# Gated feed-forward of a decoder step: the first convolution tap on ScalarE, and tiles evicted in pairs

## What was changed

The first tap with the bias is computed by ScalarE (`first_tap`) from the evicted tile, and VectorE does taps 1 and 2 only. VectorE's order in a pass becomes: two evictions, the taps of both, the gating product, the third eviction, the first pair's low part, the fourth eviction, then the second pair's taps, product and low part. ScalarE's order has the first taps between the weight splits.

```diff
+                    def first_tap(i, j):
+                        act.wait_ge(sm["tile_read"], i * 4 + (t0 + at + j + 1))
+                        o = j % 2 * FT + f0 + j // 2
+                        tap = par[:, bass.ds(i * 2 + (PCOL["ffn_dw_w"] + 3 * l * 2 * FT + o), 1)]
+                        bias = par[:, bass.ds(i * 2 + (PCOL["ffn_dw_b"] + l * 2 * FT + o), 1)]
+                        rd = raw[:, j, 2 + SEQ:RAW].rearrange("p (b t) -> p b t", b=DB)
+                        f(cv[:, j, 0:SEQ], raw[:, j, 0:SEQ], ACT.Identity, scale=tap, bias=bias)
+                        f(cv[:, j, SEQ:T].rearrange("p (b t) -> p b t", b=DB), rd[:, :, 0:DS], ACT.Identity, scale=tap, bias=bias)\
+                            .then_inc(w["tap_ready"], 1)
+
                     def iteration(i, n_hi):
                         w_hi(l, at + AHEAD, i, n_hi)
+                        first_tap(i, 0)
                         w_hi(l, at + 1 + AHEAD, i, n_hi)
+                        first_tap(i, 1)
                         gate(i, 0)
                         w_hi(l, at + 2 + AHEAD, i, n_hi)
                         hid_high(i, 0)
+                        first_tap(i, 2)
                         w_hi(l, at + 3 + AHEAD, i, n_hi)
+                        first_tap(i, 3)
                         gate(i, 1)
                         hid_high(i, 1)
...
-                per = 4 * 5
+                per = 4 * 3
...
+                    def taken(i, j):
+                        dve.wait_ge(sm["tile_full"], i * 4 + (t0 + at + j + 1))
+                        dve.wait_ge(w["hist_ready"], i * 4 + (2 * f0 + j + 1))
...  (the three multiplies out of PSUM as before)
+                            .then_inc(sm["tile_read"], 1)
+
+                    def convolved(i, j):
...
+                        dve.wait_ge(w["tap_ready"], i * 4 + (2 * f0 + j + 1))
+                        for n in (1, 2):
+                            if n == 2:
+                                dve.wait_ge(chain, i * per + (f0 // 2 * per + 3 * j + 2))
...
+                            v.scalar_tensor_tensor(cv[:, j, 0:SEQ], rp[:, n:n + SEQ], tap, cv[:, j, 0:SEQ], ALU.mult, ALU.add).then_inc(chain, 1)
+                            ins = v.scalar_tensor_tensor(cd, rd[:, :, n:n + DS], tap, cd, ALU.mult, ALU.add)
+                            ins.then_inc(chain if n == 1 else w["conv_ready"], 1)
...
-                                v.tensor_scalar(cv[:, j, 0:SEQ], rp[:, 0:SEQ], tap(0), bias, ALU.mult, ALU.add).then_inc(chain, 1)
-                                v.tensor_scalar(cd, rd[:, :, 0:DS], tap(0), bias, ALU.mult, ALU.add).then_inc(chain, 1)
...
+                        taken(i, 0)
+                        taken(i, 1)
+                        convolved(i, 0)
+                        convolved(i, 1)
+                        gated(i, 0)
+                        taken(i, 2)
+                        hid_low(i, 0)
+                        taken(i, 3)
+                        convolved(i, 2)
+                        convolved(i, 3)
+                        gated(i, 1)
+                        hid_low(i, 1)
```

More of the change, by code:

```diff
@@ L331, in build @@
         FF = [{n: sem(f"{n}{l}") for n in ("raw_ready", "hist_ready", "conv_ready", "gate_ready", "hid_ready",
-                                           "tails", "no_hist", "cvd", "w_hi", "w_lo",
+                                           "tails", "no_hist", "cvd", "tap_ready", "w_hi", "w_lo",
                                            "h_hi", "h_lo", "hid32_ready", "hid_hi", "hid_lo")} for l in range(2)]
@@ L1958, in ffn @@
                     f0 = 2 * m0
-                    with dve.Fori(0, m1 - m0) as i:
[L1960 to L1982, removed]
-                                v.tensor_scalar(cv[:, j, 0:SEQ], rp[:, 0:SEQ], tap(0), bias, ALU.mult, ALU.add).then_inc(chain, 1)
-                                v.tensor_scalar(cd, rd[:, :, 0:DS], tap(0), bias, ALU.mult, ALU.add).then_inc(chain, 1)
[L1985 to L1999, removed]
@@ new lines, in taken @@
+                    def taken(i, j):
+                        dve.wait_ge(sm["tile_full"], i * 4 + (t0 + at + j + 1))
+                        dve.wait_ge(w["hist_ready"], i * 4 + (2 * f0 + j + 1))
+                        s = tset(t0 + j)
+                        v.tensor_tensor(raw[:, j, 2:2 + HALF], ps[:, s:s + HALF], tmp[:, 2, 0:HALF], ALU.mult)
+                        v.tensor_tensor(raw[:, j, 2 + HALF:2 + SEQ], ps[:, s + 512:s + 512 + SEQ - HALF], tmp[:, 2, HALF:SEQ], ALU.mult)
+                        v.tensor_tensor(raw[:, j, 2 + SEQ:RAW].rearrange("p (b t) -> p b t", b=DB)[:, :, 2:2 + DS],
+                                        ps[:, s + 512 + SEQ - HALF:s + 512 + HALF].rearrange("p (b t) -> p b t", b=DB),
+                                        tmp[:, 2, SEQ:T].rearrange("p (b t) -> p b t", b=DB), ALU.mult)\
+                            .then_inc(sm["tile_read"], 1)
@@ new lines, in convolved @@
+                    def convolved(i, j):
+                        q, z = j // 2, j % 2
+                        rp = raw[:, j, 0:2 + SEQ]
+                        rd = raw[:, j, 2 + SEQ:RAW].rearrange("p (b t) -> p b t", b=DB)
+                        cd = cv[:, j, SEQ:T].rearrange("p (b t) -> p b t", b=DB)
+                        dve.wait_ge(w["tap_ready"], i * 4 + (2 * f0 + j + 1))
+                        for n in (1, 2):
+                            if n == 2:
+                                dve.wait_ge(chain, i * per + (f0 // 2 * per + 3 * j + 2))
+                            o = PCOL["ffn_dw_w"] + (3 * l + n) * 2 * FT + z * FT + f0 + q
+                            tap = par[:, bass.ds(i * 2 + o, 1)]
+                            v.scalar_tensor_tensor(cv[:, j, 0:SEQ], rp[:, n:n + SEQ], tap, cv[:, j, 0:SEQ], ALU.mult, ALU.add).then_inc(chain, 1)
+                            ins = v.scalar_tensor_tensor(cd, rd[:, :, n:n + DS], tap, cd, ALU.mult, ALU.add)
+                            ins.then_inc(chain if n == 1 else w["conv_ready"], 1)
@@ new lines, in gated, with hid_low @@
+                    def gated(i, q):
+                        dve.wait_ge(w["gate_ready"], i * 2 + (f0 + q + 1))
+                        dve.wait_ge(w["conv_ready"], i * 4 + (2 * f0 + 2 * q + 2))
+                        dve.wait_ge(chain, i * per + (f0 // 2 * per + 6 * q + 6))
+                        v.tensor_tensor(cv[:, 2 * q, :], cv[:, 2 * q, :], cv[:, 2 * q + 1, :], ALU.mult)\
+                            .then_inc(w["hid32_ready"], 1)
+                    def hid_low(i, q):
+                        dve.wait_ge(w["hid_hi"], i * 2 + (f0 + q + 1))
+                        v.tensor_tensor(hidsplit[:, 1, bass.ds(i * 2 + (f0 + q) % KT, 1), :], cv[:, 2 * q:2 * q + 1, :],
+                                        hidsplit[:, 0, bass.ds(i * 2 + (f0 + q) % KT, 1), :].bitcast(F32), ALU.subtract)\
+                            .then_inc(w["hid_lo"], 1)
```

## What the kernel has to compute

```python
def _conv_ffn(x, buf, w_in, dw_w, dw_b, w_out):
    h, new_buf = _causal_dwconv(x @ w_in, buf, dw_w, dw_b)   # depthwise, width 3
    g, u = jnp.split(h, 2, axis=-1)
    return (jax.nn.silu(g) * u) @ w_out, new_buf
...
h = _rmsnorm(x, p['norm_gain'][i, 2])
f, fb = _conv_ffn(h, st_ffn[i], p['ffn_w_in'][i], p['ffn_dw_w'][i], p['ffn_dw_b'][i], p['ffn_w_out'][i])
x = x + _rmsnorm(f, p['norm_gain'][i, 3])
```

## Baseline

| | |
|---|---|
| median of 3 runs | 1886.91 us (1879.47 to 1888.04) |
| profiled execution | 1889.22 us, span 1887.4 us |
| TensorE matmul busy | 1776.4 us (94%) |
| VectorE busy | 1146.8 us (61%) |
| ScalarE busy | 528.3 us (28%) |
| GpSimd busy | 557.8 us (30%) |
| chain that ended last | PE 76%, DVE 13%, issue 7%, ACT 2% |
| first tap, prompt tokens (L1983) | 88 x 956 ns on VectorE |
| first tap, decode tokens (L1984) | 566 ns on VectorE (mean of 22 between 900 and 1250 us) |
| other taps, prompt tokens (L1987) | 176 x 924 ns on VectorE |

### Profiler output for the unedited kernel

One profiled execution on the slowest core, in us unless ns is written; L12 is line 12 of the kernel. 1 busy time (PEld: TensorE's weight loads), 2 busy tenths in 40 slices (PEclk: granted clock), 3 DMA queues, 4 the chain that ended last, 5 costly groups with the idle time before them and its releaser, 6 DMA issues.

```text
span 1887.4 us, 43797 instructions
## 1 busy us (share of the span) xinstructions
PE 1776.4 (94%) x18719; PEld 1604.9 (85%) x18719; DVE 1146.8 (61%) x1909; ACT 528.3 (28%) x899; POOL 557.8 (30%) x527
## 2 busy tenths in 40 slices
PE   6999998999989979999999998999797989999998
PEld 5777778988986769999999996774597989999998
DVE  6248426556555048866838456999408884857735
ACT  2036221222323133222222223002444222222213
POOL 0000001112113144445444444002044454444433
PEclk8999999999998989999999998999898999999999
DMA  5211200000001421223232231213021223232222
GB/s 164 78 34 56 74 1 15 4 15 15 4 14 47 108 62 46 83 73 102 61 107 78 85 95 51 68 42 93 7 63 45 68 67 103 71 95 86 61 83 76
DMA packets 228846, 117.89 MB, mean 62 GB/s; under 512 B 26337, under 2 KB 226489, under 8 KB 228537
## 3 DMA queue, kind: packets, MB, share of 16 engines
q1 hardware_dynamic: 227291, 115.01, 21.5%
q10 hardware_dynamic: 1390, 0.44, 0.1%
HBM read 109.48 MB, written 6.67 MB: 62 GB/s over the span
## 4 chain that ended last, share of the span: by engine, by line
PE 76%; DVE 13%; issue 7%; ACT 2%; DVEq 1%; DMA 1%; SPq 0%; ACTq 0%; POOL 0%
PE ps L930 36%; PE ps L548 19%; PE ps L713 13%; PE ps L644 4%; PE ps L1087 2%; DVE arena L1800 1%; DVE arena L1984 1%; DVE tmp L1579 1%; DVE arena L1988 1%; DVE x L1605 1%; PE ps L559 1%; DVE arena L1802 1%; PE ps L1097 1%; DVE arena L1967 1%; DVE arena L1993 1%
## 5 line engine op out<-in xcount | busy, mean ns | idle before, releaser
L930 PE MATMUL ps<-hsplit,wsplit 128*128 128x288 f32 x4608 | 628.7, 299 | 38.0 <-DVE hsplit L1609 21.7
L930 PEld LDWEIGHTS ps<-hsplit,wsplit 128*128 128x128 f32 x4608 | 624.3, 191 | 41.5 <-issue 27.0
L2162 POOL TENSOR_TENSOR wsplit<-arena,wsplit 128x1024 fp32r<-128x1024 f32 (+2 forms) x152 | 324.1, 2137 | 314.8 <-ACT wsplit L1380 314.0
L548 PE MATMUL ps<-arena 128*128 128x288 f32 x1344 | 329.8, 407 | 2.1 <-DMA arena<-rwkv_wk 1.4
L548 PEld LDWEIGHTS ps<-arena 128*128 128x128 f32 x1344 | 254.2, 190 | 76.5 <-ACT arena L1211 4.1
L930 PE MATMUL ps<-hidsplit,wsplit 128*128 128x288 f32 x2112 | 288.4, 298 | 7.1 <-DVE arena L1969 5.7
L930 PEld LDWEIGHTS ps<-hidsplit,wsplit 128*128 128x128 f32 x2112 | 285.2, 191 | 8.4 <-DVE arena L1969 6.4
L713 PE MATMUL ps<-arena 64*64 64x64 f32 (+2 forms) x7008 | 269.4, 230 | 22.4 <-DVE arena L1800 13.1
L713 PEld LDWEIGHTS ps<-arena 64*64 64x64 f32 x7008 | 241.2, 138 | 42.5 <-DVE arena L1800 18.0
L1380 ACT ACTIVATE wsplit<-arena 128x1024 fp32r<-128x1024 f32 (+2 forms) x152 | 142.2, 945 | 294.5 <-PE ps L930 215.7
L1987 DVE SCALAR_TENSOR_TENSOR arena<-arena,par 128x512 f32<-128x512 f32 x176 | 162.5, 924 | 23.3 <-DVE arena L1984 6.2
(11 more groups left out here) (234 smaller groups left out, 1725.5 us busy)
## 6 DMA issues: line engine op xcount, KB each, us to landing
arena<-ffn_w_in SPq DMA_DIRECT2D x88, 512.0 KB, 3.9
arena<-ffn_w_out SPq DMA_DIRECT2D x48, 384.0 KB, 3.5
arena<-conv_w_in SPq DMA_DIRECT2D x16, 512.0 KB, 4.0
arena<-rwkv_wk SPq DMA_DIRECT2D x8, 512.0 KB, 7.3
arena<-rwkv_wr SPq DMA_DIRECT2D x8, 512.0 KB, 4.0
arena<-rwkv_wv SPq DMA_DIRECT2D x8, 512.0 KB, 4.1
arena<-rwkv_wo SPq DMA_DIRECT2D x8, 512.0 KB, 4.4
arena<-ffn_w_out SPq DMA_DIRECT2D x16, 256.0 KB, 2.7
```

Of the source, the lines that this page charges most:

```text
L548: ins = pe.matmul(ps[0:m, o:o + HALF], lhs, rhs[:, HALF * z:HALF * z + HALF], start=st, stop=sp)
L930: ins = pe.matmul(ps[:, s + 512 * z:s + 512 * z + HALF], lhs(u, i), rhs[:, v, j, HALF * z:HALF * z + HALF], start=i == 0 and n == 0, stop= ...
L2162: p.tensor_tensor(wsplit[:, at % 4, 1, 0:nf], ring[:, at % 2, 0:nf], wsplit[:, at % 4, 0, 0:nf].bitcast(F32), ALU.subtract)\
```

## A guess before measuring

TensorE was taken to bound the feed-forward, except at each layer's start, where VectorE does. 1886.9 us - 22 recovered + 1 at the layers' ends, less 1 us of gain for leftover stalls: 1867 us, range 1861 to 1875.

## Measured

Run time went down by 1.0%.

The changed kernel takes 1868.86 us (median of 6 runs, 1863.48 to 1870.64); the kernel before, run beside it, 1888.91 us (6 runs, 1879.47 to 1890.23). The ratio is 0.9899, 95% interval 0.9883 to 0.9915: faster by 1.0%, or 20.05 us between the medians.

What follows compares the result with a forecast made beforehand.

Steps and rivals of the forecast that it cites:

- The bottleneck and the gain to be had: First four loop passes of each feed-forward layer: VectorE sets the end; 22.2 us lost together, nearly all recoverable; later passes gain nothing.
- stalls left over: First pass after the change: 1 us of stalls was expected to remain, taken off the gain.
- What the gain was put down to: Early passes: first tap leaving VectorE saves 0.956 + 0.566 us and some 0.2 us of gap a tile, 6.9 us a pass.
- The length of the pass: VectorE's pass of four tiles in the early passes: from 28.7 us to about 20.8 us, under TensorE's 25.6 us.
- The first pair's low part behind the third eviction: VectorE's new order in a pass: hides the 1.0 us wait before the first low part.
- The end of the layer: Last pair's low part comes some 0.3 us later at a layer's end; with the pause, 1 us for both layers.
- The strongest case against: Weight splits late in ScalarE's queue: each of 22 passes could lose 0.9 us, ending at 1897 us; slower overall given 0.02.
- ScalarE's own load: ScalarE takes on about 3.5 us a pass, at 28% busy.

## Afterwards

### Why the prediction was right, and where its steps missed

**The cause.** At the start of each feed-forward layer VectorE was slower than TensorE. TensorE makes the four tiles of a loop pass in 25.6 us (76.80 us for three passes); VectorE needed 28.7 us in the second and the third of its four passes there, its waits included, and it begins with three finished tiles in front of it. In four passes TensorE so lost 10.8 us in the first layer and 11.4 us in the second. The change brought VectorE's pass to 23.8 us and the loss to 0.2 us. Six kernels that do the same work in other places and orders show that the loss goes with this length, waits included. The pass is the second of the four in the second layer; the third is within 0.4 us of it, the fourth is shorter in every kernel (24.9 us before), so the excess, four times what the pass has over 25.6 us, is a measure and no exact sum:

| kernel | VectorE's pass | excess | measured loss, layer 1 and 2 |
|---|---|---|---|
| first tap on ScalarE, old order | 29.3 us | 14.7 us | 17.1 and 15.6 us |
| before | 28.7 us | 12.4 us | 10.8 and 11.4 us |
| new order, first tap on VectorE | 27.1 us | 6.0 us | 3.5 and 5.0 us |
| change, third tile's taps before the fourth eviction | 26.0 us | 1.6 us | 1.9 and 1.9 us |
| change, low part not delayed | 25.4 us | none | 0.2 and 0.2 us |
| the change | 23.8 us | none | 0.2 and 0.2 us |

The loss is the length of the stretch less 124.0 us, 930 matmuls at TensorE's undisturbed pace. It holds more than waits: behind some of the pauses the granted clock of TensorE fell, which cost about 1.5 us each time, once in each layer before the change, three times in the first and twice in the second with the first tap on ScalarE and the old order, and once, in the second layer only, with the new order and the first tap on VectorE (hence 3.5 us and 5.0). In the kernel before and in the one with the first tap on ScalarE and the old order, no wait of VectorE from its first eviction to the end of these passes was for TensorE, so VectorE was not being held up by the engine that it holds up.

**The bottleneck and the gain to be had** were read rightly: 22.2 us of loss in the first passes of both layers, nothing to gain in the later ones. 21.8 us came back, and the later groups of 576 matmuls take 76.96 us before and after. The time fell by 20.05 us where 20 were forecast. That so round an agreement came out is partly luck: 1 us of the gain was taken off for stalls left over, where 0.4 us stayed, while the layers' ends cost 2.2 us in place of 1. The forecast of 1867 us itself is 1.9 us under the 1868.9 measured, as it was counted from 1886.9 us, and the kernel before has a median of 1888.9 us over six runs. Of the 22.2 us, 15.5 us were waits for evictions and weight splits; that the rest was mostly slower matmuls behind the 2.86 us pause was misread: these are about 3 of 6.7 us, and the greater part is some 0.25 us at each of the twelve pauses, which the list of waits leaves out. Not all four passes need 28.7 us either: only the second and the third do.

**What the gain was put down to** was only half of it. The prediction had the pass fall because the first tap leaves VectorE, and counted the new order for 1.0 us of a hidden wait. The hand-over from ScalarE had no term at all. With the tap moved and the old order kept the kernel took 1896.6 us against 1889.3 us, slower by 0.48% (0.30 to 0.65%): behind each single eviction VectorE waited 1.5 to 1.8 us for ScalarE's two instructions (0.82 and 0.43 us) and the hand-over, 6.2 us a pass. With the order alone it took 1881.9 us, 7.4 us less than before. Alone they come to nothing, 7.3 us lost and 7.4 us won; together they give 20. Two evictions in a row are what keep VectorE busy while ScalarE computes the tap; in the changed kernel it waits 1.0 us a pass for it.

**The length of the pass** was mis-sized: 20.8 us forecast, 23.8 us measured. It cost nothing in time because both lie under 25.6 us: only 1.8 us of room was left where 4.8 us were expected. The prediction took the first tap's mean times of 0.956 and 0.566 us, and these hold waiting of another kind. While GpSimd subtracts to make a weight's low part (2.4 us before and 2.6 us after, four times a pass), a VectorE instruction whose operands all lie in SBUF, the on-chip working memory, lasts until it is through: one that takes 0.75 us alone lasted 2.70 us. Groups of VectorE in one pass, before (1481.6 to 1510.3 us):

```profile
L1987 DVE SCALAR_TENSOR_TENSOR arena<-arena,par 128x512 f32<-128x512 f32 x8 | 10.0, 1249 | 1.3 <-DVE arena L1984 0.4 <-DVE arena L1988 0.3
L1983 DVE TENSOR_SCALAR arena<-arena,par 128x512 f32<-128x512 f32 x4 | 3.4, 852 | 0.8 <-DVE arena L1969 0.8
L1984 DVE TENSOR_SCALAR arena<-arena,par 128x64 f32<-128x64 f32 x4 | 3.3, 832 | 0.0
...
L1993 DVE TENSOR_TENSOR arena<-arena 128x576 f32<-128x576 f32 x2 | 1.5, 758 | 0.4 <-DVE arena L1988 0.4
```

and after (1468.0 to 1491.8 us):

```profile
L1998 DVE SCALAR_TENSOR_TENSOR arena<-arena,par 128x512 f32<-128x512 f32 x8 | 9.0, 1121 | 1.6 <-ACT arena L1482 1.0 <-DVE arena L1999 0.2
L1999 DVE SCALAR_TENSOR_TENSOR arena<-arena,par 128x64 f32<-128x64 f32 x8 | 4.3, 543 | 0.0
L2007 DVE TENSOR_TENSOR arena<-arena 128x576 f32<-128x576 f32 x2 | 3.4, 1718 | 0.4 <-DVE arena L1999 0.4
```

Undisturbed, these instructions take 0.75 us (a later tap), 0.28 us (the same for decode tokens), 0.55 and 0.31 us (the first tap) and 0.76 us (the product). Before, the busy time over that was 4.0 + 1.2 + 2.1 = 7.3 us a pass; after it is 3.0 + 2.1 + 1.9 = 7.0 us. The stretching did not leave with the taps, it moved to what was left. What the move really took off is 4 x (0.55 + 0.31) = 3.4 us and 1.5 us of gaps ahead of the taps (2.1 us before, 0.6 us after). From 28.7 us, less these, less 0.8 us of the low part's wait and 0.3 us of stretching, plus 1.0 us for the tap, the pass comes to 23.7 us, against 23.8 us measured. The Trainium skill, "SBUF — State Buffer", section "SBUF: two separate sides", says that VectorE and GpSimd share a port pair as an exclusive lock, kept for a whole instruction, which a VectorE instruction needs if it runs in a two-port mode or has two SBUF inputs, the latter only against a GpSimd instruction that reads SBUF, as the subtraction does. By that rule, the trace agrees: the evictions, whose first input is in PSUM, keep their 450, 380 or 381, and 213 or 215 ns in both passes, while the taps and the product stretch to as much as 2.8 us.

**The first pair's low part behind the third eviction** was given 1.0 us a pass. It takes 1.65 us off the pass, but with the low part put back in front of that eviction the kernel took 1869.9 us, the same: the pass is 25.44 us then, and only what lies above 25.6 us is on the path. This was right in direction as a part of the pass and worth nothing in time, by a margin of 0.16 us.

**The end of the layer** was mis-sized: 1 us for both layers, 2.2 us measured. Before, the last pair's low part was done 6.9 us after the last eviction began, which the 54 matmuls ahead of its use (7.2 us) just covered. Now it is done 8.0 us after (1096.95 to 1104.94), 1.1 us later where 0.3 us was forecast. What stood between the last eviction and the last tile's later taps was that tile's first tap, 1.69 us, of which 0.88 us was stretching; now it is the third tile's two later taps, 2.90 us, of which 1.06 us is stretching. Undisturbed that is 0.8 us against 1.8 us, 1.0 us apart. With the first tap at its mean of 0.956 + 0.566 = 1.5 us they are only 0.3 us apart, so this is the miss of the pass once more: the mean held the stretching. With the third tile's taps put ahead of the fourth eviction the pause was gone and 2.3 us came back, but the pass rose to 26.0 us and cost 3.4 us in the early stretches; the kernel took 1869.4 us.

**The strongest case against** was that every weight split now stands behind an eviction and a tap in ScalarE's queue. In the passes at TensorE's pace this cost nothing; no wait of TensorE for a weight split is left. ScalarE's own load was larger than the 3.5 us a pass forecast, about 4.5 us ((627.5 - 528.3) / 22), and it is still busy for only 34% of the span.

### What to carry to other kernels

Where one engine feeds another in a loop, compare the length of its pass, waits included, with the other's pace; time falls only by what lies above that pace, and only in the passes where it lies above. Moving an instruction to another engine trades its duration for a hand-over: it pays if there is independent work to put between the two, and the work must be moved with it, or the kernel may become slower. When sizing the move, take the undisturbed duration of what is moved, not its mean: the time that it spent blocked by a third engine nearly all stayed behind here.

### What the runs showed of the hardware that was not expected

- Handing two short instructions to ScalarE and back (0.82 and 0.43 us long) left VectorE idle for 1.46 to 1.84 us a time when nothing lay between.
- The time by which GpSimd's four subtractions (2.4 to 2.6 us each) stretched VectorE's instructions was 7.3 us a pass with the first taps on VectorE, 7.0 us in the changed kernel and 6.2 us with the first taps on ScalarE and the old order (3.0 us of it in the later taps for prompt tokens, 2.1 us in those for decode tokens, 1.1 us in the low part). It changed little when 8 of a pass's 28 VectorE instructions between SBUF tensors left. Single instructions of 0.28 us lasted 2.4 us.
- The granted clock of TensorE fell behind some pauses and not behind others of like length. Behind a pause of 2.86 us in the kernel before, the mean over the next 72 matmuls was 0.85; with the first tap on ScalarE and the old order it was 0.94 over the 192 matmuls behind 2.35 us, and 1.00 behind 3.32 us; with the new order and the first tap on VectorE it was 0.76 over the 42 matmuls behind 2.45 us, and 1.00 behind 2.65 us. Each fall cost about 1.5 us on top of the pause.
- The first taps on ScalarE brought no further load of a function table: six at the weight splits' line and six at the gate's, before and after. The Trainium skill, "ScalarE: Activation LUTs", section "Table sets: the hidden batching unit", has identity in every table set; by that, the trace agrees.
